# Three row subtractions moved to GpSimd, and suffix sums taken as accumulated fp32r products

## The chip, the cores and the metric

One Trainium2 chip, all eight cores, one launch. Core c computes rows 128c to 128c+127 of the sequence. The cores do not talk to each other: what a core needs of earlier rows it computes again from the earlier tiles of x. The metric is the device time in microseconds (us) of the slowest core.

## The reference, cut to what matters

One layer works on x (1024 rows of 1024) in three sub-layers, each with a norm before and after: a token mixer, a cross-attention to 256 memory rows, and a SwiGLU feed-forward. Only one part of the token mixer, the gated linear attention, is touched here:

```python
loga = log_sigmoid(a_lr @ w_gate_up + b_gate) / GATE_TAU      # (rows, 4 heads x 64)
cum = cumsum(loga, within a chunk of 64 rows)
k_dec = k * exp(cum_end - cum)                                # decay to the end of the chunk
u_c = k_dec^T v                                               # per chunk and head, 64 x 128
state = exp(cum_end) * state + u_c                            # over the chunks, read at each chunk's end
o_t = q_t^T state
```

What a row of k weighs in a later state is thus k times the exponential of the sum of all log gates that come after that row: a suffix sum over rows.

## The kernel before, in words

**The state from earlier tiles.** Each core has its own tile of 128 rows (tile 0) and up to seven earlier tiles (tiles 1 to 7, going backwards in time; a core that has fewer gets zeros). For every tile it computes keys and gate inputs from the normed rows (`keys`), turns the gate columns (`turn_gate`, `gate_rows`), multiplies them by the gate weights (`gate`), takes the log sigmoid (VectorE `gate` and `gate_sum`, ScalarE `gate_exp` and `gate_ln`), forms the sums of all log gates that come later (`suffix` on TensorE), exponentiates them (`decays`), and multiplies the keys by that (`kdec`). Instead of forming values of an earlier tile, the kernel adds the outer product of its raw rows and its weighted keys, over all seven tiles, in four PSUM banks (`outer`), and applies the value weights once afterwards.

**Two fp32r parts for each number.** Products run in fp32r, and precision is kept by splitting both factors: a high part (a rounded copy) and a low part (the number less its high part). `three` issues high by high, low by high and high by low. ScalarE makes most high parts (`split_half`, lines 606 and 608), VectorE the low ones (lines 924 and 926), so every weight slab of 128x2048 passes through both engines before TensorE uses it. An x slab holds a tile twice: its first 1024 columns are the turned tile (for `keys`), its last 1024 the rows (for `outer`). `rows_lo` of VectorE makes the low part of the rows: one subtraction of 128x1024 for a tile, written over the raw data.

**Suffix sums.** The chain in `suffix` is one fp32 product for a tile: a triangular mask times `loga`. From tile 2 on the running total of all tiles between must be added. It is put into row 0 of `loga` before the product: ScalarE copies row 0 of the last sums (`first_sums`, line 671), GpSimd saves row 0 of the last log gates and adds both (`total`, lines 533 and 540), and the mask `later_and_total` has ones in its row 0.

**The order.** Each engine runs a list written out by hand, with semaphores between. Steps i = 0 to 10 (`STEPS`) run as a software pipeline: in step i TensorE does the keys of tile i, the gate of tile i-1, the suffix sums of tile i-2 and the outer product of tile i-3. In step 8 the keys are replaced by the q projection, in steps 9 and 10 by the two slabs of the v projection (`values`). VectorE does in step i: `kdec(i-3)`, `gate_rows(i-1)`, in steps 8 to 10 `rows_lo(i-4)`, then `kdec_lo(i-3)`, `gate_sum(i-2)`, `gate(i-1)`, in steps 7 to 10 two pieces of `memory_lo`, and from step 7 on the low parts of slab i (`split`). ScalarE does `decays(i-3)`, `gate_exp(i-2)`, `first_sums(i-3)`, two `memT_hi`, `kdec_hi(i-3)`, `gate_ln(i-2)`, the high parts of slab i, and then the high part of the rows of slab i-3. `outer(i)` waits for `kd_lo_ready` and for the low part of slab i-1. SP's DMA list reloads a slab's place when TensorE counts it as used (`slab_used`); GpSimd issues no DMA.

Z (the gate product), and from tile 2 on the suffix sums, lie in PSUM bank 6; the turned gate columns (AT) in bank 7.

Of the kernel before, what the change touches and what calls it, by code (L numbers as in the profile page):

```python
# [25 lines left out]
P = 128  # L26
# [62 lines left out]
def build(nc, x_tiles, x_own, opening, mem, mem_t, weights, w_ffn_c, w_gate, ln_vectors,  # L89
# [16 lines left out]
    DVE_TILES = (1, 2)  # L106
    assert D == 1024 and MT == 2

    ctx = ExitStack()
    with ctx:  # L110
# [86 lines left out]
        loga = place("loga", [P, 2, KW], F32, gate_at + 13 * K)  # L197
# [3 lines left out]
        row_gates = place("row_gates", [P, 2, KW], F32, post_at)  # L201
# [3 lines left out]
        row_sums = place("row_sums", [P, KW], F32, mem_row_at)  # L205
# [8 lines left out]
        later = sbuf("later", [P, P])  # L214
        later_in_chunk = sbuf("later_in_chunk", [P, P])
        later_and_total = sbuf("later_and_total", [P, P])
        inchunk = sbuf("inchunk", [P, 2])
# [4 lines left out]
        aT = sbuf("aT", [P, 2, P], F32R)  # L222
        decay = sbuf("decay", [P, 4])
# [75 lines left out]
        row_kept, row_sums_read, total_ready = sem("row_kept"), sem("row_sums_read"), sem("total_ready")  # L299
# [14 lines left out]
        y_squared, y_scaled, x_ready = sem("y_squared"), sem("y_scaled"), sem("x_ready")  # L314
        y_half, y_first, y_log = sem("y_half"), sem("y_first"), sem("y_log")
# [162 lines left out]
        def _(pool):  # L478
            pool.memset(ident[:, :], 0.0).then_inc(consts, 1)
            pool.memset(later[:, :], 1.0).then_inc(consts, 1)  # L480
            pool.memset(later_in_chunk[:, :], 1.0).then_inc(consts, 1)
            pool.memset(later_and_total[:, :], 1.0).then_inc(consts, 1)
            pool.memset(inchunk[:, :], 0.0).then_inc(consts, 1)
            pool.memset(a_rows[:, :, :], 0.0).then_inc(consts, 1)
            pool.memset(half[:, :], -0.5).then_inc(consts, 1)
            pool.memset(eps[:, :], EPS).then_inc(consts, 1)
            pool.wait_ge(consts, 8)
# [3 lines left out]
            pool.affine_select(out=later[:, :], in_=later[:, :], compare_op=ALU.is_gt, fill=0.0,  # L491
                               base=0, pattern=[[-1, P]], channel_multiplier=1).then_inc(consts, 1)
            pool.affine_select(out=later_in_chunk[:, :], in_=later_in_chunk[:, :], compare_op=ALU.is_gt, fill=0.0,
                               base=0, pattern=[[-1, P]], channel_multiplier=1).then_inc(consts, 1)
            pool.affine_select(out=later_and_total[:, :], in_=later_and_total[:, :], compare_op=ALU.is_gt, fill=0.0,
                               base=0, pattern=[[-1, P]], channel_multiplier=1).then_inc(consts, 1)

            pool.memset(a_rows[:, :, GATE_PASS[0] + RANK:GATE_PASS[1] + RANK + 1:GATE_PASS[1]], 1.0).then_inc(consts, 1)
            pool.wait_ge(consts, 13)

            pool.memset(later_and_total[0:1, :], 1.0).then_inc(consts, 1)
            pool.memset(inchunk[0:CHUNK, 0:1], 1.0).then_inc(consts, 1)
            pool.wait_ge(consts, 15)
            pool.memset(inchunk[CHUNK:P, 1:2], 1.0).then_inc(consts, 1)
            pool.wait_ge(consts, 16)
            pool.memset(later_in_chunk[CHUNK:P, 0:CHUNK], 0.0).then_inc(consts_done, 1)
# [8 lines left out]
            norms = [0]  # L515

# [11 lines left out]
            def total(i):  # L528

                if i < TILES - 1:  # L530

                    pool.wait_ge(gate_l, i + 1)
                    pool.tensor_tensor(out=row_gates[0:1, i % 2, :], in0=zm[0:1, i % 2, :], in1=za[0:1, i % 2, :],
                                       op=ALU.subtract).then_inc(row_kept, 1)
                if i >= 2:
                    pool.wait_ge(row_kept, i - 1)
                    pool.wait_ge(row_sums_read, i - 1)
                    pool.wait_ge(loga_ready, i + 1)

                    pool.tensor_tensor(out=loga[0:1, i % 2, :], in0=row_sums[0:1, :],  # L540
                                       in1=row_gates[0:1, (i - 1) % 2, :], op=ALU.add).then_inc(total_ready, 1)
# [28 lines left out]
        def _(act):  # L570
# [98 lines left out]
            def first_sums(i):  # L669

                nc.scalar.activation(row_sums[0:1, :], suffix_sums(i)[0:1, :], ACT.Copy).then_inc(row_sums_read, 1)

# [62 lines left out]
            for i in range(1, STEPS):  # L735
# [5 lines left out]
                if 1 <= i - 3 < TILES - 1:  # L741
                    first_sums(i - 3)
# [167 lines left out]
        def _(dve):  # L910
# [52 lines left out]
            def gate(i):  # L963
                dve.wait_ge(z_done, i + 1)
                if i >= 2:
                    dve.wait_ge(loga_ready, i - 1)
                if i >= 3:

                    dve.wait_ge(row_kept, i - 2)
# [91 lines left out]
            for i in range(1, STEPS):  # L1061
# [5 lines left out]
                if NPRE < i < NPRE + 4:  # L1067
                    rows_lo(i - 4)
# [581 lines left out]
```

## Time and profile before

| what | value |
|---|---|
| runs | 309.57, 309.26, 296.79 us; median 309.26 |
| profiled execution | 296.73 us |
| its span, slowest core (core 1) | 295.0 us |
| spans of the eight cores | 294.1 to 295.0 us |
| TensorE busy, in the span | 281.6 us (95%) |
| VectorE busy | 240.9 us (82%) |
| ScalarE busy | 229.0 us (78%) |
| GpSimd busy | 21.5 us (7%) |
| mean granted TensorE clock, by core | 0.987 to 0.997 of 2.4 GHz |

The span goes from the first to the last instruction of the slowest core; 1.7 us of the profiled execution lie around it. The table counts an engine as busy from an instruction's start to its end, and TensorE's ends are modelled and overlap. How dense TensorE really is, is read from how many products start in a stretch. PE is TensorE, PEld its weight loads, DVE is VectorE, ACT ScalarE, POOL GpSimd.

### The profile page before, as it was taken

The page shows a single profiled execution, that of the slowest core. Times are in us where ns is not written, and L with a number is a line of the kernel's source. Part 1 is how long each engine was busy: PE and PEld are TensorE (multiplying, and loading weights), DVE is VectorE, ACT ScalarE, POOL GpSimd, SP SyncE. Part 2 cuts the span into 40 slices and gives each one's busy share as a digit, 9 for nine tenths or more (in the row PEclk, how much of TensorE's full clock was granted, in tenths as well). Part 3 has the DMA queues.
Part 4 walks back from the last instruction along what each step waited for, and adds up shares of the span by engine and source line. Part 5 has one row for each costly group of instructions (what it writes and reads, how often), then busy time and mean ns, then how long its engine had stood idle before and what let it go on. Part 6 is the DMA issues. An engine that isn't in the chain of part 4 may idle for free.

```text
span 295.0 us, 4358 instructions; the slowest of 8 cores (294.1 to 295.0 us)
## 1 busy us (share of the span) xinstructions
PE 281.6 (95%) x1622; PEld 246.3 (84%) x1622; DVE 240.9 (82%) x328; ACT 229.0 (78%) x368; POOL 21.5 (7%) x48
## 2 busy tenths in 40 slices
PE   4799999999999999999999999999999999999992
PEld 4699899888897799899888889878888888888881
DVE  1667887899978999777997875959999979998923
ACT  3679999998969998559955755879999678986712
POOL 3000224231001200011000000010000000000000
PEclk9999999999999999999999999999999999999998
DMA  7999996433589999998899499999999999999402
GB/s 171 295 324 322 347 311 221 142 144 142 197 241 285 299 348 352 281 338 301 281 293 342 137 269 322 292 325 308 327 343 246 343 333 345 329 350 334 187 0 71
DMA packets 13830, 79.94 MB, mean 271 GB/s; under 512 B 1520, under 2 KB 1904, under 8 KB 6512
## 3 DMA queue, kind: packets, MB, share of 16 engines
q1 hardware_dynamic: 13808, 79.65, 83.4%
q8 instruction: 13, 0.21, 0.3%
q14 instruction: 9, 0.07, 0.1%
HBM read 79.12 MB, written 0.52 MB: 270 GB/s over the span
## 4 chain that ended last, share of the span: by engine, by line
PE 68%; DVE 8%; ACT 4%; issue 2%; DVEq 0%; ACTq 0%
PE ps L1228 22%; PE ps L1229 22%; PE ps L1230 22%; DVE low L926 4%; PE ps L1394 3%; ACT high L608 1%; DVE low L924 1%; DVE memT_lo L999 1%; DVE res L1021 1%; DVE ybuf L1015 0%; ACT L813 0%; ACT sq_junk L590 0%; DVE mix L1127 0%; DVE kd_lo L1006 0%; ACT state L805 0%
## 5 line engine op out<-in xcount | busy, mean ns | idle before, releaser
L926 DVE SCALAR_TENSOR_TENSOR low<-raw,open_raw,high 128x512 fp32r<-128x512 f32 (+3 forms) x80 | 71.7, 959 | 7.0 <-ACT high L608 7.0
L924 DVE TENSOR_TENSOR low<-raw,high 128x1024 fp32r<-128x1024 f32 x55 | 65.4, 1229 | 6.3 <-ACT high L606 5.8
L1228 PE MATMUL ps<-high,actT_hi 128*128 128x512 f32 (+1 forms) x184 | 70.1, 381 | 0.2 <-DVE low L926 0.2
L1229 PE MATMUL ps<-high,actT_lo 128*128 128x512 f32 (+1 forms) x184 | 69.2, 376 | 0.0
L608 ACT ACTIVATE high<-raw,open_raw 128x512 fp32r<-128x512 f32 (+3 forms) x80 | 64.9, 884 | 4.9 <-PE ps L1230 2.9
L606 ACT ACTIVATE high<-raw 128x1024 fp32r<-128x1024 f32 x53 | 53.1, 1053 | 12.2 <-DMA raw<-in_weights 12.2
L1230 PE MATMUL ps<-low,actT_hi 128*128 128x512 f32 (+1 forms) x144 | 54.4, 378 | 0.0
L1228 PEld LDWEIGHTS ps<-high,actT_hi 128*128 128x128 f32 x184 | 34.6, 188 | 7.1 <-issue 0.6
L1229 PEld LDWEIGHTS ps<-high,actT_lo 128*128 128x128 f32 x184 | 34.6, 188 | 6.0
L1230 PEld LDWEIGHTS ps<-low,actT_hi 128*128 128x128 f32 x144 | 27.0, 188 | 5.2
L926 DVE SCALAR_TENSOR_TENSOR low_extra<-raw_extra,open_raw,high 128x1024 fp32r<-128x1024 f32 (+1 forms) x20 | 22.3, 1174 | 0.3 <-ACT high L608 0.3
L608 ACT ACTIVATE high<-raw_extra,open_raw 128x1024 fp32r<-128x1024 f32 (+1 forms) x20 | 20.1, 1059 | 1.4 <-PE ps L1230 1.3
L1228 PE MATMUL ps<-wka_hi,high 128*128 128x272 f32 x56 | 18.2, 325 | 0.6 <-DVE low L1049 0.6
L1228 PE MATMUL ps<-memT_hi,high 128*128 128x256 f32 x64 | 18.4, 287 | 0.2 <-DVE low L924 0.2
L1228 PE MATMUL ps<-kd_hi,high 128*128 128x256 f32 x56 | 17.4, 311 | 0.9 <-DVE kd_lo L1006 0.8
L1230 PE MATMUL ps<-memT_lo,high 128*128 128x256 f32 x64 | 18.1, 283 | 0.0
L1229 PE MATMUL ps<-memT_hi,low 128*128 128x256 f32 x64 | 18.1, 283 | 0.0
L1228 PE MATMUL ps<-high,hT_hi 128*128 128x512 f32 x44 | 17.2, 391 | 0.0
L1230 PE MATMUL ps<-wka_lo,high 128*128 128x272 f32 x56 | 17.2, 307 | 0.0
L1229 PE MATMUL ps<-wka_hi,low 128*128 128x272 f32 x56 | 17.2, 307 | 0.0
L1229 PE MATMUL ps<-high,hT_lo 128*128 128x512 f32 x44 | 17.1, 389 | 0.0
L1230 PE MATMUL ps<-kd_lo,high 128*128 128x256 f32 x56 | 15.8, 282 | 0.0
(218 smaller groups left out, 576.5 us busy)
## 6 DMA issues: line engine op xcount, KB each, us to landing
raw<-in_weights SPq DMA_DIRECT2D x46, 1024.0 KB, 11.6
raw_extra<-in_weights SPq DMA_DIRECT2D x10, 1024.0 KB, 11.2
raw<-in_x_tiles SPq DMA_DIRECT2D x13, 512.0 KB, 16.8
raw_extra<-in_w_ffn_c SPq DMA_DIRECT2D x4, 768.0 KB, 12.7
raw<-in_w_ffn_c SPq DMA_DIRECT2D x4, 768.0 KB, 13.9
open_raw<-in_opening SPq DMA_DIRECT2D x3, 400.0 KB, 7.2
mem_raw<-in_mem SPq DMA_DIRECT2D x1, 1024.0 KB, 20.2
memT_raw<-in_mem_t SPq DMA_DIRECT2D x1, 1024.0 KB, 20.4
```

The source lines that it names most:

```text
L606: ins = nc.scalar.activation(hi_of(s)[:, cs], raw_of(s)[:, cs], ACT.Copy)
L608: ins = nc.scalar.activation(hi_of(s)[:, cs], raw_of(s)[:, cs], ACT.Copy, scale=g)
L924: ins = nc.vector.tensor_tensor(lo_of(s)[:, cs], raw_of(s)[:, cs], hi, ALU.subtract)
L926: ins = nc.vector.scalar_tensor_tensor(out=lo_of(s)[:, cs], in0=raw_of(s)[:, cs], scalar=g, in1=hi, op0=ALU.mult, op1=ALU.subtract)
L999: nc.vector.scalar_tensor_tensor(out=memT_lo[:, k, :], in0=memT_raw[:, k, :], scalar=col["mem"][:, k:k + 1], in1=memT_hi[:, k, :].bitcast( ...
L1021: nc.vector.scalar_tensor_tensor(out=res[:, qs], in0=ybuf[:, qs], scalar=rstd_y[:, n:n + 1], in1=res[:, qs], op0=ALU.mult, op1=ALU.add).th ...
L1228: nc.tensor.matmul(dst, fh, mh, start=first, stop=False, skip_group_check=True)
L1229: nc.tensor.matmul(dst, fl, mh, start=False, stop=False, skip_group_check=True)
L1230: return nc.tensor.matmul(dst, fh, ml, start=False, stop=last, skip_group_check=True)
L1394: ins = nc.tensor.transpose(ps[:, TBANK[name][part], k * P:(k + 1) * P], src[:, (first + k) * P:(first + k + 1) * P], ident[:, :])
```

## The change

Two things are done.

1. The low parts of the rows of slabs 4, 5 and 6 (tiles 5, 6 and 7) are made by GpSimd: a `tensor_tensor` subtraction of 128x1024, with its own semaphore `pool_lo_ready`, for which `outer` waits. VectorE's `rows_lo` in steps 8, 9 and 10 goes.
2. The suffix sums are accumulated in PSUM bank 6 over the tiles. For tile i, two products with the mask `rest` add what tile i-1 had not yet put in, and two with the mask `later` add tile i: each pair is the high and the low part of the log gates, all in fp32r. VectorE makes these parts in `gate_sum`: the log gates (now written over `zm`), a rounded copy `lg_hi`, and the difference `lg_lo`, each behind a wait for the one before. `first_sums` (ScalarE) and `total` (GpSimd) go. Z moves to bank 7, and `turn_gate` therefore waits for `z_read`.

The masks are built in fp32 by GpSimd and rounded to fp32r by one copy at the head of VectorE's list.

```diff
+    POOL_ROWS = (4, 5, 6)
...
-        Z, AT, DEC = ps[:, 6, 0:KW], ps[:, 7, 0:P], ps[:, 7, P:P + 4]
+        Z, AT, DEC = ps[:, 7, KW:2 * KW], ps[:, 7, 0:P], ps[:, 0, KW:KW + 4]
 
         def suffix_sums(i):
 
-            return ps[:, 0, 0:KW] if i < 2 else ps[:, 6, KW:2 * KW]
+            return ps[:, 0, 0:KW] if i == 0 else ps[:, 6, 0:KW]
...
+            def rows_lo(s):
+
+                pool.wait_ge(x_hi_ready, s + 1)
+                pool.tensor_tensor(out=lo_of(s)[:, D:2 * D], in0=raw_of(s)[:, D:2 * D],
+                                   in1=hi_of(s)[:, D:2 * D].bitcast(F32), op=ALU.subtract).then_inc(pool_lo_ready, 1)
+                pool.wait_ge(pool_lo_ready, POOL_ROWS.index(s) + 1)
...
-            for i in range(1, TILES):
-                total(i)
-                if i == 4:
-                    pool.wait_ge(mem_squared, MT)
-                    rsqrt(rstd_mem[:, :], ss_mem[:, :]).then_inc(mem_rstd, 1)
+            pool.wait_ge(mem_squared, MT)
+            rsqrt(rstd_mem[:, :], ss_mem[:, :]).then_inc(mem_rstd, 1)
+            pool.wait_ge(mem_rstd, 1)
+            for s in POOL_ROWS:
+                rows_lo(s)
...
-                if 1 <= i - 3 < TILES - 1:
-                    first_sums(i - 3)
...
             def gate_sum(i):
                 dve.wait_ge(gate_l, i + 1)
 
+                nc.vector.tensor_tensor(zm[:, i % 2, :], zm[:, i % 2, :], za[:, i % 2, :],
+                                        ALU.subtract).then_inc(loga_ready, 1)
+                dve.wait_ge(loga_ready, i + 1)
+
                 if i >= 2:
-                    dve.wait_ge(suf_done, i - 1)
-                nc.vector.tensor_tensor(loga[:, i % 2, :], zm[:, i % 2, :], za[:, i % 2, :],
-                                        ALU.subtract).then_inc(loga_ready, 1)
+                    dve.wait_ge(suf_done, i if i > 2 else 1)
+                nc.vector.tensor_copy(lg_hi[:, i % 2, :], zm[:, i % 2, :]).then_inc(lg_hi_ready, 1)
+                dve.wait_ge(lg_hi_ready, i + 1)
+                nc.vector.tensor_tensor(lg_lo[:, i % 2, :], zm[:, i % 2, :], lg_hi[:, i % 2, :].bitcast(F32),
+                                        ALU.subtract).then_inc(lg_lo_ready, 1)
...
+            dve.wait_ge(consts_done, 1)
+            nc.vector.tensor_copy(masks[:, :], masks_f32[:, :]).then_inc(masks_ready, 1)
...
-                if NPRE < i < NPRE + 4:
-                    rows_lo(i - 4)
...
                 if i:
                     pe.wait_ge(aT_ready, i)
-                if i == 2:
-                    pe.wait_ge(decay_ready, 1)
+                    pe.wait_ge(z_read, i)
                 nc.tensor.transpose(AT, a_rows[:, i % 2, :], ident[:, :]).then_inc(a_turned, 1)
...
             def suffix(i):
 
+                def sums(mask, j, first):
+                    nc.tensor.matmul(suffix_sums(i), masks[:, mask], lg_hi[:, j % 2, :], start=first, stop=False,
+                                     skip_group_check=True)
+                    return nc.tensor.matmul(suffix_sums(i), masks[:, mask], lg_lo[:, j % 2, :], start=False,
+                                            stop=True, skip_group_check=True)
+
                 if i >= 2:
 
-                    pe.wait_ge(z_read, min(i + 2, TILES))
-                if i:
                     pe.wait_ge(suf_read, i)
+                    sums(rest, i - 1, False)
+                pe.wait_ge(lg_lo_ready, i + 1)
...
-                    if i >= 2:
-
-                        pe.wait_ge(total_ready, i - 1)
-                    ins = nc.tensor.matmul(suffix_sums(i), (later if i == 1 else later_and_total)[:, :], lg, start=True,
-                                           stop=True)
+                    ins = sums(later, i, i == 1)
                 ins.then_inc(suf_done, 1)
...
-                    pe.wait_ge(x_lo_ready, i)
+                    if i - 1 in POOL_ROWS:
+                        pe.wait_ge(pool_lo_ready, i - POOL_ROWS[0])
+                    else:
+                        pe.wait_ge(x_lo_ready, i)
```

## Rows read from the trace of the kernel before

**Rows 1.** Page, part 1: busy us (share of the span) and instructions.
```profile
PE 281.6 (95%) x1622; PEld 246.3 (84%) x1622; DVE 240.9 (82%) x328; ACT 229.0 (78%) x368; POOL 21.5 (7%) x48
```

**Rows 2.** Windows: stretch, length, busy us (instructions) by engine, clock, DMA share, GB/s.
```profile
40.00:50.00 10.00, 10.00 (x82) 9.89 (x81) 7.77 (x15) 9.79 (x24) 4.18 (x5) 1.00 0.79 258
60.00:80.00 20.00, 19.61 (x122) 17.08 (x121) 19.96 (x34) 17.94 (x36) 3.58 (x4) 1.00 0.43 158
103.00:150.00 47.00, 46.98 (x306) 43.16 (x307) 41.64 (x46) 36.64 (x46) 1.65 (x4) 1.00 0.95 312
```

**Rows 3.** Waits: who waited for whom, us in total, times, longest.
```profile
DVE actT_lo L1028 <- ACT actT_hi L714: 7.4, 4, 4.7
PE ps L1408 <- POOL later_in_chunk L506: 3.8, 1, 3.8
PEld ps L1228 <- DVE kd_lo L1006: 2.2, 5, 0.5
```

**Rows 4.** Chain that ended last, 59 to 69 us: start, us on it, what.
```profile
59.26 0.40 DVE kd L991
59.85 0.32 DVE low L924
60.91 0.41 DVE kd_lo L1006
62.02 0.42 DVE za L971
63.16 0.47 DVE memT_lo L999
63.63 2.65 DVE low L926 x4
66.28 0.40 DVE kd L991
67.73 0.42 DVE kd_lo L1006
68.20 0.39 PE ps L1228
```

**Rows 5.** Timeline of GpSimd and VectorE where they meet: start, us, engine, line.
```profile
39.18 0.75 POOL L533 TENSOR_TENSOR row_gates<-zm,za 1x256 f32<-1x256 f32 x1 [4.38 <-ACT za L658]
39.25 0.97 DVE L979 TENSOR_TENSOR loga<-zm,za 128x256 f32<-128x256 f32 x1
60.49 1.76 POOL L533 TENSOR_TENSOR row_gates<-zm,za 1x256 f32<-1x256 f32 x1 [5.23 <-ACT za L658]
62.22 0.73 POOL L540 TENSOR_TENSOR loga<-row_sums,row_gates 1x256 f32<-1x256 f32 x1
62.36 0.87 DVE L999 SCALAR_TENSOR_TENSOR memT_lo<-memT_raw,open_raw,memT_hi 128x256 fp32r<-128x256 f32 x1
```

**Rows 6.** Timeline of ScalarE in steps 7 and 8: start, us, engine, line.
```profile
59.69 0.42 ACT L678 ACTIVATE kd_hi<-kd 128x256 fp32r<-128x256 f32 x1
62.77 1.04 ACT L606 ACTIVATE high<-raw 128x1024 fp32r<-128x1024 f32 x1
```

**Rows 7.** Groups by line and shape: busy us, mean ns of one; idle before.
```profile
L924 DVE TENSOR_TENSOR low<-raw,high 128x1024 fp32r<-128x1024 f32 x13 | 16.3, 1254 | 0.8 <-ACT high L606 0.5 <-issue 0.2
L961 DVE CAST aT<-ps 128x128 fp32r<-128x128 f32 x8 | 2.3, 290 | 2.8 <-PE ps L1272 2.6
L1641 POOL MEMSET const-float32-0.0<- 128x1 f32 x1 | 0.1, 98 | 0.3 <-issue 0.3
```

**Rows 8.** Timeline of TensorE around one suffix product.
```profile
41.57 0.60 PE L1307 MATMUL ps<-loga,later_and_total 128*128 128x256 f32 x2
42.12 0.28 PE L1229 MATMUL ps<-kd_hi,low 128*128 128x256 f32 x1
```

**Rows 9.** Windows of core 3, where its clock fell; columns as in Rows 2.
```profile
6.74:10.15 3.41, 1.66 (x12) 1.42 (x11) 1.33 (x3) 1.41 (x4) 0.00 (x0) 1.00 0.89 249
10.15:13.57 3.42, 2.27 (x11) 2.11 (x10) 3.14 (x8) 3.31 (x8) 0.00 (x0) 0.50 1.01 335
```

More of the change, by code:

```diff
@@ L196, in build @@
         za = place("za", [P, 2, KW], F32, gate_at + 11 * K)
-        loga = place("loga", [P, 2, KW], F32, gate_at + 13 * K)
+        lg_hi = place("lg_hi", [P, 2, KW], F32R, gate_at + 13 * K)
         e_sb = place("e_sb", [P, 2, KW], F32, own_at + 4 * K)
@@ L200, in build @@
         post_at = region(4 * K)
-        row_gates = place("row_gates", [P, 2, KW], F32, post_at)
+        lg_lo = place("lg_lo", [P, 2, KW], F32R, post_at)
         kdec_own = place("kdec_own", [P, KW], F32, post_at + 2 * K)
@@ L213, in build @@
         ident = sbuf("ident", [P, P])
[L214 to L217, printed above, removed]
         wg_raw = place("wg_raw", [P, KW], F32, own_at + 8 * K)
@@ L222, in build @@
         aT = sbuf("aT", [P, 2, P], F32R)
+        masks_f32 = place("masks_f32", [P, 3 * P + 2], F32, mem_at)
+        masks = sbuf("masks", [P, 3 * P + 2], F32R)
+        rest, later_in_chunk, later, inchunk = [slice(0, P), slice(P, 2 * P), slice(2 * P, 3 * P),
+                                                slice(3 * P, 3 * P + 2)]
         decay = sbuf("decay", [P, 4])
@@ L479, in _ @@
             pool.memset(ident[:, :], 0.0).then_inc(consts, 1)
[L480 to L483, printed above, removed]
+            pool.memset(masks_f32[:, rest], 0.0).then_inc(consts, 1)
+            pool.memset(masks_f32[:, 1 * P:3 * P], 1.0).then_inc(consts, 1)
+            pool.memset(masks_f32[:, inchunk], 0.0).then_inc(consts, 1)
@@ L484, in _ @@
             pool.memset(a_rows[:, :, :], 0.0).then_inc(consts, 1)
+            pool.memset(eps[:, :], EPS).then_inc(consts, 1)
             pool.memset(half[:, :], -0.5).then_inc(consts, 1)
-            pool.memset(eps[:, :], EPS).then_inc(consts, 1)
-            pool.wait_ge(consts, 8)
+            pool.wait_ge(consts, 7)
             pool.affine_select(out=ident[:, :], in_=ident[:, :], compare_op=ALU.not_equal, fill=1.0,
                                base=0, pattern=[[-1, P]], channel_multiplier=1).then_inc(consts, 1)
-            pool.affine_select(out=later[:, :], in_=later[:, :], compare_op=ALU.is_gt, fill=0.0,
+            pool.affine_select(out=masks_f32[:, rest], in_=masks_f32[:, rest], compare_op=ALU.is_gt, fill=1.0,
@@ L492, in _ @@
                                base=0, pattern=[[-1, P]], channel_multiplier=1).then_inc(consts, 1)
[L493 to L496, printed above, removed]
+            for mask in (later_in_chunk, later):
+                pool.affine_select(out=masks_f32[:, mask], in_=masks_f32[:, mask], compare_op=ALU.is_gt, fill=0.0,
+                                   base=0, pattern=[[-1, P]], channel_multiplier=1).then_inc(consts, 1)
@@ L505, in _ @@
-            pool.wait_ge(consts, 16)
-            pool.memset(later_in_chunk[CHUNK:P, 0:CHUNK], 0.0).then_inc(consts_done, 1)
+            pool.memset(masks_f32[CHUNK:P, 3 * P + 1:3 * P + 2], 1.0).then_inc(consts, 1)
+            pool.wait_ge(consts, 14)
+            pool.memset(masks_f32[CHUNK:P, P:P + CHUNK], 0.0).then_inc(consts_done, 1)
             pool.wait_ge(consts_done, 1)
@@ new lines, in suffix @@
+                pe.wait_ge(lg_lo_ready, i + 1)
+                if i == 0:
+                    pe.wait_ge(masks_ready, 1)
+                    sums(later_in_chunk, 0, True)
+                    for pr in range(2):
+                        cs = slice(pr * P, (pr + 1) * P)
+                        nc.tensor.matmul(DEC[:, 2 * pr:2 * pr + 2], lg_hi[:, 0, cs], masks[:, inchunk],
+                                         start=True, stop=False, skip_group_check=True)
+                        ins = nc.tensor.matmul(DEC[:, 2 * pr:2 * pr + 2], lg_lo[:, 0, cs], masks[:, inchunk],
+                                               start=False, stop=True, skip_group_check=True)
+                else:
+                    ins = sums(later, i, i == 1)
@@ L1407, in _ @@
             for _ in range(6):
-                nc.tensor.matmul(ps[:, 7, KW:KW + P], later[:, :], ident[:, :], start=True, stop=True)
+                nc.tensor.matmul(ps[:, 7, KW:KW + P], ident[:, :], ident[:, :], start=True, stop=True)
             first, second = range(0, KT // 2), range(KT // 2, KT)
@@ L1472, in _ @@
             pe.wait_ge(aT_ready, TILES)
-            pe.wait_ge(decay_ready, 1)
+            pe.wait_ge(z_read, TILES)
             project("u", act_T, [(U_, 0, CW)], 4)
```

43 lines of the change are left out of this document (7 added, 36 removed).

## The prediction, made before the changed kernel was run

> **What bounds the kernel now.** I read the busy shares first: TensorE 95%, VectorE 82%, GpSimd 7% [rows 1]. That average hides two regimes, which the windows show by their counts. From 40 to 50 us TensorE starts 82 products in 10 us, one per 0.122 us, and VectorE is busy 7.8 of 10 [rows 2]: TensorE bounds, and fp32r products of 256 or 272 columns set the pace. From 60 to 80 us VectorE is busy 19.96 of 20 us while TensorE loses 0.4 us [rows 2]. Here both are full, and VectorE has no idle time to give. After 103 us TensorE is busy 46.98 of 47 us [rows 2], so what is late by then is not won back.
>
> The waits then say where VectorE holds TensorE: five waits for `kd_lo`, 2.2 us in all, the longest 0.5 [rows 3]. The chain of waits shows the same from inside: from 59 to 68 us it runs through VectorE alone, `kd`, the rows' low part, `kd_lo`, the gate, two `memT_lo`, four slab pieces, the next `kd` and `kd_lo`, then TensorE's outer product at 68.20 [rows 4]. So a microsecond added to VectorE's list between 59 and 75 us is nearly a microsecond of the end, and one taken away is worth only what TensorE waits there.
>
> The last view is the timeline where GpSimd and VectorE meet. VectorE's subtraction of 128x256 takes 0.41 alone (`kd_lo`, same form [rows 4]) and 0.97 when GpSimd's began 0.07 us before it; it ends 0.29 us after GpSimd's end (40.22 against 39.93). A `memT_lo` needs 0.47 alone [rows 4] and 0.87 behind a GpSimd subtraction, ending 0.28 after it [rows 5]. But `za`, which reads PSUM, keeps its 0.42 beside GpSimd [rows 4, 5]. The other way round, a GpSimd subtraction that comes while VectorE runs one two-input operation behind the other takes 1.76 instead of 0.73 [rows 5]. So a VectorE operation with two SBUF inputs and a GpSimd one exclude each other; the later one waits.
>
> **The change, part by part.**
>
> *Products.* An fp32 suffix product costs TensorE 0.43 us: from its start at 41.57 to the second product behind it at 42.12, less one product of 0.12 [rows 8]. Four fp32r products cost 4 x 0.122 = 0.49. For tiles 2 to 7 that is 6 x 0.06 = +0.4 us; tiles 0 and 1 need two products in place of one, 0.24 for 0.43, -0.2 each. Together 0.0.
>
> *Rounding and splitting.* `gate_sum` gets a rounded copy and a subtraction. The subtraction is `kd_lo`'s form, 0.42 [rows 4]. The copy of 128x256 is bounded by 0.29 (a cast of half the columns out of PSUM [rows 7]) and 0.42; I take 0.29, since it has one input. Together with both waits +0.72 on VectorE, for each of eight tiles. In steps 2 to 7 VectorE's idle 2.2 us in 10 [rows 2] cover it, and without that cover it would be 6 x 0.72 = 4.3 us. In steps 8 and 9 nothing covers it: +0.72 each. On the other side, the meetings with `total` go: 0.87 - 0.47 = 0.40 in each of these steps.
>
> *`first_sums` and `total` gone.* ScalarE comes to `kd_hi` earlier; TensorE can get back at most its longest wait there, 0.5 [rows 3]. I take 0.3. New waits: `turn_gate` for `z_read` stands behind a half of the keys, some 1.5 us after that read, and queues nothing; `suffix` waits for `lg_lo` with the outer product's second half behind it, and the `total` that it waited for took longer than copy and subtraction (0.73 after a delayed 0.97 [rows 5]).
>
> *Masks.* GpSimd is done with constants at 3.8 us, VectorE's first work waits until 4.7 [rows 3]. The copy of 386 columns fits in those 0.9 us: nothing. Without that cover it would cost under 0.7.
>
> *Rows by GpSimd.* VectorE loses three subtractions of 1.25 us [rows 7]. What does GpSimd need for 128x1024? No row has it. Above: 4 x 0.73 = 2.92 [rows 5]. Below: VectorE's own 1.25. I take 2.6, nearest to GpSimd's own row, with its fixed part at the 0.10 of an almost empty instruction [rows 7]: 4 x 0.63 + 0.10.
>
> The Trainium skill, "GPSIMD Engine Reference", section "Performance versus the Vector engine", states 4497 ns for such an operation of 2048 fp32 elements; half of it is an estimate of 2.25 us, and the sum below would be about 1.1 us less, near 300.0.
>
> Tile 5: the high part is there early (VectorE took its low part at 59.85 without waiting for it [rows 4]), but VectorE's list holds the port until `kd` ends at 59.66. GpSimd then runs to 62.26, and `kd_lo` ends 0.29 later, 62.55 for 61.32: **+1.2**.
>
> Tile 6: its high part ends at 63.81 [rows 6], as VectorE is in the PSUM-read gate operations (late by 1.2 + 0.7). GpSimd runs to 66.41; the first `memT_lo`, due at about 64.4, ends at 66.70 instead of 64.87: +1.83. From `kd`'s end to `kd_lo` there were 1.05 us with the rows' subtraction between; now only `kd_hi` (0.42 [rows 6]) with its handoffs lies there, 0.5: -0.55. With +0.72 - 0.40: **+1.6**.
>
> Tile 7: the high part comes while VectorE runs its four slab pieces back to back (2.65 [rows 4]); GpSimd gets in as `kd` ends, and holds 2.6 + 0.29 - 0.42 = 2.47 where 1.05 stood: +1.4. With +0.72 - 0.40: **+1.7**.
>
> Sum: 1.2 + 1.6 + 1.7 - 0.3 + 0.0 = +4.2 to 4.5, say 4.3, and the profiled execution's 296.73 becomes **301.0 us**, 1.5% more. With GpSimd's 2.92 it is 302.0, with 1.25 about 297. That execution agrees with the lowest of the runs shown (296.79); their median, 309.26, lies 4.2% above it, and I forecast against the former.
>
> **Rivals.**
>
> *Not slower: the port is not lost.* If GpSimd's long operation lets VectorE through, or is about as short as VectorE's, the three subtractions leave a full engine. With 1.25 the terms are -0.1, +0.2 and +0.4, less 0.3: 296.9. With no exclusion at all, `kd_lo` of tile 5 comes 0.7 earlier, each later step gains 0.2, and `kd_hi` 0.3: 295.3. It cannot be much below: TensorE's waits for `kd_lo` are 2.2 us in all. For it: no row shows a long GpSimd operation. Against it: three meetings in rows 5, in both directions. It decides if GpSimd's operation takes under 1.3 us. Chance 0.24.
>
> *Slower by over 2%: TensorE's clock falls.* Between the outer product of tile 5 (62.55 + 24 x 0.122 + 0.5 = 66.0) and the v products, which need half of a slab's low part (66.70 + 0.40 + 2.65 / 2 = 68.4), TensorE idles 2.4 us. On core 3 a stretch with only 1.66 us of busy TensorE was followed by 3.42 us at 0.50 of 2.4 GHz, that is 1.2 [rows 9]. Such a fall costs 1.7 us of product time, one twice as long 3.4; with a part of it inside waits that are there anyway I take +2.5, 303.5. It decides once that gap is one piece and not several. Against it: the clock stood at 1.00 from 40 us on through every wait. Chance 0.2.
> The Trainium skill, "TensorE: Matmul & The Clock Gate", Part 1, says that an idle TensorE is gated down to half rate until it has been busy again; core 3's rows agree.
>
> *The products are not what they say.* If the new products ran at the fp32 pace, 4 x 0.43 - 0.43 = 1.3 us per tile, six tiles would give +7.7: 304 with VectorE unburdened, more with it. Against it: every fp32r product of this form already runs at 0.122 [rows 2]. Chance 0.03.
>
> **How the numbers follow.** Forecast 0.5, clock 0.2, port 0.24, products 0.03, and 0.03 for something faster that I do not see. The prediction is the likeliest, 301.0; its own range is 299.0 to 302.5. The range 295.0 to 305.0 takes in the port and clock cases. Two per cent, about what a measurement of this kernel can tell from no change, is 5.9 us: slower than 302.7 is most of the clock case (0.17), the product case (0.03) and a sixth of the forecast (0.08), 0.28; faster than 290.8 is 0.03; within, 0.69.
>
> **What would show it.** GpSimd's three subtractions in the timeline: 2.3 to 2.9 us each, with VectorE's `kd_lo` or `memT_lo` stretched to end 0.3 us after them. The outer product of tile 5 at about 62.5 instead of 61.3, that of tile 6 near 71, that of tile 7 later still; TensorE idle 2 us ahead of the v products; no change in spacing from 103 us on. Wrong if GpSimd's operations take under 1.3 us, if VectorE's two-input operations run at their usual lengths beside them, or if the waits for `kd_lo` shrink.

## The result, and the profile after

The changed kernel is slower: the ratio of the runs that can be compared is **1.0188, 95% interval [1.0163, 1.0213]**, that is 302.09 and 302.11 us against 296.35 and 296.79. The medians over all runs, 314.57 and 309.26 us, hold executions in which the cores of a die showed a lower clock, and the comparison leaves those out. The profiled execution took 302.09 us with a span of 300.1 on core 4, the slowest core, which is shown below.

Part 1 of the page, busy us (share of the span) and instructions by engine; it answers [rows 1]:

```profile
PE 279.0 (93%) x1634; PEld 244.4 (81%) x1634; DVE 246.5 (82%) x342; ACT 227.5 (76%) x362; POOL 19.0 (6%) x37
```

GpSimd is busy less than before, and VectorE 5.6 us more, though three subtractions of 1.25 us left it. An engine that waits for a port counts as busy, and so do the new copies and subtractions: in the runs below that make only one part of the change, VectorE's busy time is 243.2 (split products alone) and 243.7 us (rows alone). The windows (stretch, length, then busy us and instructions of PE, PEld, DVE, ACT, POOL, the granted clock, DMA share, GB/s) answer [rows 2]:

```profile
40.00:50.00 10.00, 10.00 (x85) 10.00 (x84) 8.02 (x17) 9.54 (x22) 1.18 (x2) 1.00 0.88 273
60.00:80.00 20.00, 14.72 (x97) 13.01 (x96) 18.85 (x28) 12.75 (x26) 6.99 (x4) 1.00 0.39 132
103.00:150.00 47.00, 46.59 (x308) 42.58 (x308) 42.84 (x53) 38.59 (x52) 3.69 (x6) 1.00 0.97 308
```

The loss stands between 60 and 80 us: TensorE is busy 14.72 us where it was 19.61. Ahead of it and behind it TensorE is as full as before. The waits from 40 to 103 us (who waited for whom: us in total, times, longest), against the third row of [rows 3]:

```profile
PE ps L1214 <- DVE low L909: 5.0, 3, 2.6
PEld ps L1214 <- DVE low L909: 1.9, 1, 1.9
PEld ps L1214 <- DVE kd_lo L992: 1.3, 1, 1.3
PE ps L1214 <- DVE kd_lo L992: 1.1, 1, 1.1
```

From 30 us on, the stretch of all the `kd_lo` waits in [rows 3], there are two of them instead of five: the weight loads' go from 2.2 to 1.7 us in all, the products' from 0.8 to 1.3. The large ones are new: products that wait for the low part of a weight slab. (The smallest of the three, 0.80 us at 57.47, also stands in the run with the split products alone; the other two are shown below.) Why these parts are late is in the timeline of GpSimd and VectorE, [rows 5] of before (start, us, engine, line, operation; in brackets the idle time ahead and what ended it):

```profile
57.55 4.00 POOL L517 TENSOR_TENSOR low<-raw,high 128x1024 fp32r<-128x1024 f32 x1 [12.53 <-ACT high L595]
57.63 0.88 DVE L909 SCALAR_TENSOR_TENSOR low<-raw,open_raw,high 128x256 fp32r<-128x256 f32 x2
...
58.82 0.48 DVE L977 SCALAR_TENSOR_TENSOR kd<-k_sb,rstd,e_sb 128x256 f32<-128x256 f32 x1
59.79 2.05 DVE L992 TENSOR_TENSOR kd_lo<-kd,kd_hi 128x256 fp32r<-128x256 f32 x1 [0.28 <-ACT kd_hi L663]
...
63.61 2.39 POOL L517 TENSOR_TENSOR low<-raw,high 128x1024 fp32r<-128x1024 f32 x1 [2.05 <-ACT high L595]
63.67 2.61 DVE L985 SCALAR_TENSOR_TENSOR memT_lo<-memT_raw,open_raw,memT_hi 128x256 fp32r<-128x256 f32 x1
66.60 0.74 DVE L909 SCALAR_TENSOR_TENSOR low<-raw,open_raw,high 128x512 fp32r<-128x512 f32 x1
...
73.78 0.75 DVE L909 SCALAR_TENSOR_TENSOR low<-raw,open_raw,high 128x512 fp32r<-128x512 f32 x1
74.03 2.74 POOL L517 TENSOR_TENSOR low<-raw,high 128x1024 fp32r<-128x1024 f32 x1 [8.03 <-ACT high L595]
74.45 2.87 DVE L909 SCALAR_TENSOR_TENSOR low<-raw,open_raw,high 128x512 fp32r<-128x512 f32 x1
78.20 0.42 DVE L992 TENSOR_TENSOR kd_lo<-kd,kd_hi 128x256 fp32r<-128x256 f32 x1 [0.48 <-ACT kd_hi L663]
```

Each of the three GpSimd subtractions meets one VectorE operation with two SBUF inputs and holds it: `kd_lo` 2.05 instead of 0.42, a `memT_lo` 2.61 instead of 0.47, a slab piece 2.87 instead of 0.74. Each ends 0.28 to 0.55 us after GpSimd's. The three stalls are 1.63 + 2.14 + 2.13 = 5.90 us; the three subtractions that VectorE no longer makes were 3 x 1.25 = 3.76.

TensorE's side of the same (idle time ahead in brackets):

```profile
61.89 0.39 PE L1214 MATMUL ps<-kd_hi,high 128*128 128x256 f32 x1 [1.12 <-DVE kd_lo L992]
68.14 0.47 PE L1214 MATMUL ps<-high,actT_hi 128*128 128x512 f32 x1 [2.64 <-DVE low L909]
70.73 0.39 PE L1216 MATMUL ps<-low,actT_hi 128*128 128x512 f32 x1
70.95 0.28 PE L1214 MATMUL ps<-kd_hi,high 128*128 128x256 f32 x1
77.37 0.50 PE L1214 MATMUL ps<-high,actT_hi 128*128 128x512 f32 x1 [1.52 <-DVE low L909]
```

The three idle stretches follow the three stalls. The outer product of tile 6 starts right behind the v products, without idle time of its own. The chain of waits (start, us on it, what) goes through VectorE up to the last of these products, where in [rows 4] it reached TensorE at 68.20:

```profile
63.67 3.00 DVE memT_lo L985 x2
66.67 2.65 DVE low L909 x4
...
73.12 4.21 DVE low L909 x3
...
77.37 0.50 PE ps L1214
```

To compare kernels I use the spacing of TensorE's own milestones, because the start of the first outer product moves by some tenths of a microsecond from one execution to the next. o1 to o7 are the starts of the outer products of tiles 1 to 7 (their first `kd_hi`, `high` product), K0 is the first product with `memT_hi`. Each entry is the median over the eight cores of the difference in us, in the profiled execution, so the columns add up only nearly:

```
                                  o1->o4 o4->o5 o5->o6 o6->o7 o7->K0  o1->K0  K0->end
before                             20.44   7.68   6.83   6.14  28.68   69.78   192.24
after                              19.92   8.93  10.45   6.58  28.95   74.80   192.33
split products alone               19.92   8.05   7.22   6.43  28.67   70.30   191.92
GpSimd rows alone                  20.44   8.55   9.59   6.89  28.58   74.03   192.04
split products, unread GpSimd      19.92   9.54   8.22   8.07  28.69   74.44   192.01
after, one row by GpSimd           19.91   8.05   7.22   8.19  28.58   71.96   191.95
after, rows in four pieces         19.93   9.65   7.83   7.32  29.02   73.75   191.95
split products, memory later       19.92   7.55   6.43   6.20  28.87   68.97   192.24
before, memory later               20.45   7.54   6.41   6.04  28.87   69.30   192.06
after, memory later                19.92   8.40   8.30   7.01  29.22   72.86   192.11
```

From o1 to K0 the change costs 5.02 us, and from K0 to the end 0.09: what was lost by 80 us was not won back, and nothing was added.

### The profile page after: what moved, and what is told of

Its sections match the earlier page's. It is cut to its first block, busy times and chain, and to the rows that moved or that the text cites. A ratio compares the mean times of both kernels' runs of the same rounds, so it can differ in the third digit from the quotient of the medians.

```text
span 300.1 us, 4361 instructions; the slowest of 8 cores (299.2 to 300.1 us)
## 1 busy us (share of the span) xinstructions
PE 279.0 (93%) x1634; PEld 244.4 (81%) x1634; DVE 246.5 (82%) x342; ACT 227.5 (76%) x362; POOL 19.0 (6%) x37
## 4 chain that ended last, share of the span: by engine, by line
PE 66%; DVE 11%; ACT 4%; issue 3%; DVEq 0%; ACTq 0%
PE ps L1214 21%; PE ps L1215 21%; PE ps L1216 21%; DVE low L909 5%; PE ps L1381 3%; DVE memT_lo L985 1%; ACT high L597 1%; DVE res L1007 1%; DVE ybuf L1001 0%; ACT L796 0%; DVE zm L957 0%; ACT kd_hi L663 0%; DVE low L907 0%; ACT sq_junk L579 0%; DVE kd_lo L992 0%
## 5 line engine op out<-in xcount | busy, mean ns | idle before, releaser
L909 DVE SCALAR_TENSOR_TENSOR low<-raw,open_raw,high 128x512 fp32r<-128x512 f32 (+3 forms) x80 | 73.8, 986 | 7.5 <-ACT high L597 7.4
L907 DVE TENSOR_TENSOR low<-raw,high 128x1024 fp32r<-128x1024 f32 x52 | 61.2, 1221 | 4.2 <-ACT high L595 4.1
L1214 PE MATMUL ps<-wka_hi,high 128*128 128x272 f32 x56 | 17.3, 309 | 0.4 <-DVE low L1037 0.4
L1214 PE MATMUL ps<-kd_hi,high 128*128 128x256 f32 x56 | 16.1, 288 | 1.3 <-DVE kd_lo L992 1.3
L1216 PE MATMUL ps<-wka_lo,high 128*128 128x272 f32 x56 | 16.5, 294 | 0.0
L1215 PE MATMUL ps<-wka_hi,low 128*128 128x272 f32 x56 | 16.5, 294 | 0.0
```

The lines of the kernel that those rows point to most:

```text
L907: ins = nc.vector.tensor_tensor(lo_of(s)[:, cs], raw_of(s)[:, cs], hi, ALU.subtract)
L909: ins = nc.vector.scalar_tensor_tensor(out=lo_of(s)[:, cs], in0=raw_of(s)[:, cs], scalar=g, in1=hi, op0=ALU.mult, op1=ALU.subtract)
L1214: nc.tensor.matmul(dst, fh, mh, start=first, stop=False, skip_group_check=True)
L1215: nc.tensor.matmul(dst, fl, mh, start=False, stop=False, skip_group_check=True)
L1216: return nc.tensor.matmul(dst, fh, ml, start=False, stop=last, skip_group_check=True)
```

## The experiments

### Split products alone, and GpSimd's rows alone

The change has two parts. The first run keeps the split suffix products and gives the rows back to VectorE:

```
-    POOL_ROWS = (4, 5, 6)
+    POOL_ROWS = ()
...
+                if NPRE < i < NPRE + 4:
+                    rows_lo(i - 4)
```

> The changed kernel with the rows' low parts of all tiles on VectorE again; only the suffix sums by split fp32r products stay. Theory P (GpSimd's subtractions hold the SBUF port and VectorE stands): GpSimd has no long operation left, so the loss goes. Up to tile 4's outer product the gain of 0.5 us stays, steps 8 and 9 pay 0.72 - 0.40 on VectorE each: 296.5 us, 296.0 to 297.3, ratio to the kernel before about 1.000. Rival S (the rounding and splitting in VectorE's full stretch is what costs): 0.72 us and its waits in each step stay, 299 to 302, ratio 1.01 to 1.02.

Measured: one execution that can be compared, 297.39 us, beside 295.5 to 297.3 of the kernel before on the same chip; no ratio. o1 to K0 is 0.52 longer than before: 0.52 gained by o4, then 0.37, 0.39 and 0.29 lost at tiles 5, 6 and 7. Its VectorE around tile 5, by the timeline:

```profile
59.82 1.22 DVE L907 TENSOR_TENSOR low<-raw,high 128x1024 fp32r<-128x1024 f32 x1
60.95 0.42 DVE L992 TENSOR_TENSOR kd_lo<-kd,kd_hi 128x256 fp32r<-128x256 f32 x1
```

The low part of the row is back (1.22) and `kd_lo` is at its own 0.42. The second run is the kernel before with the rows given to GpSimd and nothing else; `total` stays on GpSimd, with a row's subtraction behind it:

```
+    POOL_ROWS = (4, 5, 6)
...
             for i in range(1, TILES):
                 total(i)
+                if i >= 5:
+                    rows_lo(i - 1)
...
-                if NPRE < i < NPRE + 4:
-                    rows_lo(i - 4)
...
-                    pe.wait_ge(x_lo_ready, i)
+                    if i - 1 in POOL_ROWS:
+                        pe.wait_ge(pool_lo_ready, i - POOL_ROWS[0])
+                    else:
+                        pe.wait_ge(x_lo_ready, i)
```

> The kernel before with only the rows of slabs 4 to 6 moved to GpSimd; the fp32 suffix products and the running total in row 0 stay. Theory P: the three stalls are there without the splitting: about +1.2, +1.3 and +1.4 us at the outer products of tiles 5, 6 and 7, and a little more where GpSimd's running total now stands behind the long subtraction; 300.5 us, 299.5 to 302, ratio 1.010 to 1.018. Rival S: VectorE is relieved of 3 x 1.25 us and nothing is added to it: 295 to 296.5, ratio 0.995 to 1.000.

Measured: 300.0 us, ratio 1.012 [1.0091, 1.015]; o1 to K0 4.25 longer. Four of its rows in the timeline:

```profile
57.66 3.67 POOL L549 TENSOR_TENSOR low<-raw,high 128x1024 fp32r<-128x1024 f32 x1 [2.96 <-ACT high L618]
59.57 2.04 DVE L1018 TENSOR_TENSOR kd_lo<-kd,kd_hi 128x256 fp32r<-128x256 f32 x1 [0.28 <-ACT kd_hi L690]
63.60 2.61 DVE L1011 SCALAR_TENSOR_TENSOR memT_lo<-memT_raw,open_raw,memT_hi 128x256 fp32r<-128x256 f32 x1
73.69 2.87 DVE L938 SCALAR_TENSOR_TENSOR low<-raw,open_raw,high 128x512 fp32r<-128x512 f32 x1
```

The same three operations are held for the same times without any split product in the kernel. The two parts cost 0.52 + 4.25 = 4.77 us of the 5.02: nearly all of the loss comes with GpSimd's rows.

### The port, or a result that comes late?

In both kernels with GpSimd's rows TensorE also needs GpSimd's result. In the changed kernel it was there 0.29, 4.62 and 1.85 us before `kd_lo`, which the same outer product needs (GpSimd ends at 61.55, 66.00 and 76.77, `kd_lo` at 61.84, 70.62 and 78.62), so it was not what came last. To take it out altogether, this run keeps the rows on VectorE and lets GpSimd do three operations of the same tile size at the same places, a multiplication by one that nobody waits for:

```
-            for s in POOL_ROWS:
-                rows_lo(s)
+            for n, s in enumerate((4, 5, 6)):
+                pool.wait_ge(x_hi_ready, s + 1)
+                pool.tensor_tensor(out=res[:, :], in0=res[:, :], in1=one[:, 0:1].broadcast_to([P, D]),
+                                   op=ALU.mult).then_inc(pool_lo_ready, 1)
```

> As the run with the rows back on VectorE, but GpSimd makes three products of 128x1024 (this core's own rows of x times one, written back unchanged) at the times of the three subtractions, and nobody waits for them until long after. Theory P: the operations take 2.4 us or so each and VectorE's two-input operations stand for them although no result is wanted, on top of VectorE's own three subtractions: 301 to 304 us, ratio 1.015 to 1.025. Rival L (TensorE only waits for GpSimd's late low parts; VectorE is free beside it): as without them, 296.0 to 297.3, ratio 1.000.

Measured: 301.73 and 302.34 us, ratio 1.019 [1.0141, 1.0238]; o1 to K0 4.14 longer than with the split products alone. GpSimd and VectorE in the timeline of core 4, the slowest:

```profile
57.24 1.91 POOL L538 TENSOR_TENSOR res<-res,one 128x1024 f32<-128x1024 f32 x1 [12.54 <-ACT high L599]
57.31 2.11 DVE L913 SCALAR_TENSOR_TENSOR low<-raw,open_raw,high 128x256 fp32r<-128x256 f32 x1
64.91 1.89 POOL L538 TENSOR_TENSOR res<-res,one 128x1024 f32<-128x1024 f32 x1 [5.77 <-ACT high L599]
64.91 2.45 DVE L913 SCALAR_TENSOR_TENSOR low<-raw,open_raw,high 128x512 fp32r<-128x512 f32 x1
74.05 2.16 POOL L538 TENSOR_TENSOR res<-res,one 128x1024 f32<-128x1024 f32 x1 [7.24 <-ACT high L599]
74.37 2.38 DVE L913 SCALAR_TENSOR_TENSOR low<-raw,open_raw,high 128x512 fp32r<-128x512 f32 x1
```

A GpSimd operation that nothing depends on holds VectorE for 1.63, 1.71 and 1.64 us, 4.98 in all, and the end moves with it: on this core o1 to K0 is 4.99 longer. On six of the other cores the first two meetings fell on other operations and cost less, hence the median of 4.14. A late result of GpSimd is not needed for the loss; the meeting with VectorE is enough. The Trainium skill, "SBUF — State Buffer", section "Who interferes with whom", says that a VectorE instruction with two SBUF inputs contends with a GpSimd instruction that reads SBUF, and that the later of them is blocked for the whole of the other; these six rows agree, and the first point of the last section has rows in which the later one was not blocked.

### One row by GpSimd

If each meeting has its own price, one row must cost one meeting. Only slab 6 stays with GpSimd:

```
-    POOL_ROWS = (4, 5, 6)
+    POOL_ROWS = (6,)
...
+                if NPRE < i < NPRE + 3:
+                    rows_lo(i - 4)
```

> The changed kernel with GpSimd making the low part of slab 6 alone; VectorE makes those of slabs 4 and 5. Theory P (each GpSimd subtraction costs VectorE its own length in stalls): up to tile 6's outer product like the run with all rows back, then one stall of about 2.1 us less the subtraction that it replaces (net of the wait for kd_hi 0.55): +1.5 us to that run, 298.2 us, 297.3 to 299.2, ratio to the kernel before 1.004 to 1.009. Rival N (one operation hides in the slack and only three together cost): as the run with all rows back, ratio 0.999 to 1.003.

Measured: one execution that can be compared, 298.84 us; no ratio. o1 to K0 is 1.66 longer than with the split products alone, and the whole of it lies between o6 and o7 (8.19 against 6.43); up to o6 the spacings are those of the split products alone. So the losses are local, one per meeting. That run's single VectorE slab piece that meets GpSimd takes 2.88.

### The same rows in four pieces

A whole-instruction lock suggests short instructions. GpSimd's subtraction becomes four of 128x256:

```
+                for n in range(4):
+                    cs = slice(D + n * KW, D + (n + 1) * KW)
+                    pool.tensor_tensor(out=lo_of(s)[:, cs], in0=raw_of(s)[:, cs],
+                                       in1=hi_of(s)[:, cs].bitcast(F32), op=ALU.subtract).then_inc(pool_lo_ready, 1)
+                    pool.wait_ge(pool_lo_ready, 4 * POOL_ROWS.index(s) + n + 1)
```

> The changed kernel with each GpSimd subtraction cut into four of 128x256. If the port is held for one instruction (theory P), each piece takes 0.6 to 0.75 us by itself, no VectorE operation beside one is longer than its own length plus 0.75, and VectorE's operations go in between; the summed stall stays near 2 us per tile unless the pieces wait behind VectorE, and the outer products still need the last piece: 299.5 to 302 us, ratio 1.008 to 1.019. Rival H (the port is held from the first piece to the last, or shared): VectorE operations of 2 us and more stay, time as in the changed kernel; or none is stretched, and the time falls to 297.

Measured: 300.46 us, ratio 1.0142 [1.011, 1.0173]; o1 to K0 1.05 shorter than with whole rows. The first row in the timeline:

```profile
58.15 2.32 POOL L519 TENSOR_TENSOR low<-raw,high 128x256 fp32r<-128x256 f32 x1 [12.57 <-ACT high L597]
60.36 0.42 DVE L994 TENSOR_TENSOR kd_lo<-kd,kd_hi 128x256 fp32r<-128x256 f32 x1 [0.28 <-ACT kd_hi L665]
60.55 0.83 POOL L519 TENSOR_TENSOR low<-raw,high 128x256 fp32r<-128x256 f32 x1
60.70 0.96 DVE L959 TENSOR_TENSOR zm<-zm,za 128x256 f32<-128x256 f32 x1
61.46 0.79 POOL L519 TENSOR_TENSOR low<-raw,high 128x256 fp32r<-128x256 f32 x1
61.70 0.70 DVE L965 CAST lg_hi<-zm 128x256 fp32r<-128x256 f32 x1
62.43 0.90 DVE L967 TENSOR_TENSOR lg_lo<-zm,lg_hi 128x256 fp32r<-128x256 f32 x1
```

`kd_lo` slips through where one piece ends and the next begins, at its own 0.42, but the three operations behind it are each held for 0.4 to 0.55 us. The single long stall became several short ones, but GpSimd's four pieces now wait in turn for VectorE, 4.90 us from the first to the last, and TensorE stands for the last one (idle time ahead in brackets):

```profile
63.20 0.35 PE L1216 MATMUL ps<-kd_hi,high 128*128 128x256 f32 x1 [1.85 <-POOL low L519]
...
78.36 0.35 PE L1216 MATMUL ps<-kd_hi,high 128*128 128x256 f32 x1 [0.79 <-POOL low L519]
```

So here, unlike with whole rows, GpSimd's late result does set the outer products of tiles 5 and 7: o4 to o5 is 9.65, longer than the 8.93 with whole rows, and the gain comes behind it (o5 to o7 15.15 against 17.03). By the spacing a fifth of the loss was bought back; the intervals of the two ratios overlap.

### VectorE's list is what is full

If VectorE's order of work between 55 and 80 us sets the end, moving work out of that stretch must shorten the kernel, whoever makes the rows. The eight `memT_lo` operations are not needed before K0. Three runs move them behind the outer products, into two places where VectorE waits; the edit is the same in all:

```
-                if i - 1 in MEM_TURN:
-                    memory_lo(i - 1 - MEM_TURN[0])
...
+            memory_lo(0)
+            memory_lo(1)
             dve.wait_ge(s_read, HEADS)
...
+            memory_lo(2)
+            memory_lo(3)
             dve.wait_ge(sv_read, 1)
```

Applied to the split products alone:

> As the run with the rows back on VectorE, with the four pairs of memT_lo moved from steps 7 to 10 to behind the low parts of the first u slab and ahead of the gating norm, where VectorE waits for ScalarE. It tests that VectorE's list is what sets TensorE's starts between 57 and 75 us. Theory P: 0.8 us less per step there, TensorE's waits ahead of the outer products of tiles 5 to 7 go (1.0 to 1.5 us): 295.3 us, 294.8 to 296.2, ratio 0.995 to 0.998. Rival: TensorE is the bound there already and the moved work is late for the memory keys: 296.5 to 298.

Measured: 295.49 us, ratio 0.9972 [0.9952, 0.9992]; o1 to K0 0.81 shorter than before, 1.33 shorter than without the move. The window answers the second row of [rows 2], and the group of `memT_lo` gives its count, least, median and largest duration in ns, and when the first and the last start:

```profile
60.00:80.00 20.00, 19.94 (x134) 18.12 (x133) 19.45 (x34) 18.33 (x35) 0.00 (x0) 1.00 0.49 161
...
L985 DVE SCALAR_TENSOR_TENSOR memT_lo<-memT_raw,open_raw,memT_hi x8: 479/479/480, 82.3 to 90.1; 128x256 fp32r<-128x256 f32 x8
```

TensorE loses 0.06 us between 60 and 80 where the kernel before lost 0.39. Is that the split products' doing? The same move in the kernel before:

> The kernel before with the memT_lo pairs moved out of steps 7 to 10, as in the run of that name with split products. If VectorE's list between 57 and 75 us is the bound in the kernel before too, 0.8 us per step go from it and TensorE's waits for kd_lo with them: 295.3 us, 294.8 to 296.2, ratio 0.994 to 0.998. If the gain of the other run came from the split products (no running total to wait for), there is none here: 296.0 to 297, ratio 0.999 to 1.001.

Measured: 295.9 us, ratio 0.9979 [0.9961, 0.9997]; o1 to K0 0.48 shorter than before. Both are faster than the kernel before, by 0.2 to 0.3%, and so than the changed one; their intervals overlap: the gain belongs to the move, and no difference in time between them is shown. And in the changed kernel:

> The changed kernel with the memT_lo pairs moved out of steps 7 to 10, GpSimd's three subtractions kept. Theory P: VectorE's list, stalls included, sets TensorE's starts, so 0.8 us less per step is won there, 2.0 to 3.0 us in all, while GpSimd's port time falls on the slab pieces instead: 299.3 us, 298.5 to 300.5, ratio 1.007 to 1.013. Rival L (the lateness of GpSimd's low parts sets the outer products' starts): 301.3 to 302.5, ratio 1.016 to 1.020.

Measured: 299.35 to 300.97 us, ratio 1.0139 [1.0073, 1.0205]; o1 to K0 1.94 shorter than in the changed kernel and 3.08 longer than before. The move takes a `memT_lo` out of a meeting, but GpSimd then meets other operations: on core 5, the slowest, a slab piece of 256 columns (2.58 us), one of 512 (2.88) and `kd` (2.62 for its own 0.47). By the spacing the loss shrinks and stays. The ratio lies just above the range expected and under the rival's, and its interval takes in both; the rival is out by the waits, since on that core no product of TensorE waits for GpSimd's low part.

## Why the prediction was right or wrong

**What was compared.** The sum of 301.0 was made against the profiled execution of 296.73, and against it 302.09 is a miss of 1.1 us, inside the forecast's own range. The median of all runs, 314.57, lies outside the range of 295 to 305. The step that failed for that number is the base: the prediction noted that the median before, 309.26, lay 4.2% above the lowest run, forecast against the lowest, and gave the executions above it no term in the sum and no part of the range. Three of the five executions of the changed kernel took 314.57 to 334.03 us. Of the sum itself, the term for tile 6 failed.

**The sign and the mechanism.** A loss within 2%, by way of the port: the split-products, rows-alone and unread-GpSimd runs show it. The interval reaches to 1.0213, so 2% itself is not excluded. The working gave +4.3; o1 to K0 lost 5.0.

**Products, 0.0: right.** TensorE around the suffix products of one tile, against [rows 8]:

```profile
41.18 0.28 PE L1271 MATMUL ps<-lg_hi,masks 128*128 128x256 f32 x1
...
41.54 0.28 PE L1273 MATMUL ps<-lg_lo,masks 128*128 128x256 f32 x1
41.66 0.29 PE L1214 MATMUL ps<-kd_hi,high 128*128 128x256 f32 x1
```

Four fp32r products take 0.48 us from the first to the next outer product; 0.49 was forecast. The rival of an fp32 pace is out.

**Masks, nothing: right.** VectorE's copy ran from 3.60 to 3.96 us, and its next operation waited for ScalarE until 5.24.

**Splitting, +0.72 each: right in size, cover misjudged by one step.** The copy's and the subtraction's groups (count, least, median and largest ns, first and last start) are at the forecast 0.29 and 0.42:

```profile
L963 DVE CAST lg_hi<-zm x8: 293/294/296, 24.7 to 71.0; 128x256 fp32r<-128x256 f32 x8
L965 DVE TENSOR_TENSOR lg_lo<-zm,lg_hi x8: 425/426/426, 25.0 to 71.3; 128x256 fp32r<-128x256 f32 x8
```

With both waits, the next operation starts 1.12 us after the log gates' subtraction (61.76 to 62.88) where it started 0.34 after (61.24 to 61.58): +0.78. For tiles 6 and 7 the forecast net was 0.72 - 0.40 = 0.32; the split products alone lost 0.39 and 0.29. But "in steps 2 to 7 VectorE's idle time covers it" was wrong at its end: tile 5's spacing grew by 0.37 there too.

**`first_sums` and `total` gone, -0.3:** -0.52 by o4, in both kernels with the split products. Right in sign, 0.2 too small; 0.38 of it lies between o3 and o4. Which of the things that went made it was not tried apart.

**GpSimd's subtraction, 2.6 us:** 2.39 where it starts at once. The Trainium skill, "GPSIMD Engine Reference", section "Performance versus the Vector engine", gave an estimate of 2.25; the measurement is 6% above it, nearer than the 2.6 taken from [rows 5].

**Tile 5, +1.2: the sum right, by two misses that cancel.** It was +1.25. GpSimd did wait until `kd` ended: `kd` ends at 59.30, GpSimd's at 61.55, 2.25 apart, and `kd_lo` ends 0.29 later, as forecast. This alone is 0.87 (the rows-alone run), less than 1.2 since GpSimd was shorter; the other 0.37 is the splitting that was thought covered.

**Tile 6, +1.6: the mechanism right, the size wrong. This is the term that failed.** On cores 3 and 4, where the clock stood still, o5 to o6 grew by 2.2 us (core 4: 70.95 - 61.89 = 9.06, against 6.83). The stall of `memT_lo` was 2.14 instead of 1.83. I had `memT_lo` due 0.6 us after GpSimd's start; it came 0.06 after, and so met nearly the whole of the operation. With the splitting's 0.39 and the shorter gap between `kd` and `kd_lo` (0.48 in place of 1.05, as forecast) that makes 2.14 - 0.57 + 0.39 = 1.96. The rest is a new wait that I saw but did not put into the sum: I forecast the v products at 68.4 and TensorE idle ahead of them; they started at 68.14, 2.64 us idle. But the outer product of tile 6 stands behind them in TensorE's queue. `kd_lo` was done at 70.62; the outer product began at 70.95, when the v products had been issued. TensorE's order, not `kd_lo`, had the last word there. From the end of `kd_lo` to the product that is 0.33 us, where it was 0.06 before, and 1.96 + 0.27 is the 2.2.

**Tile 7, +1.7: the size right by luck, the place wrong.** On cores 3 and 4 it was +1.8 (7.92 against 6.13 or 6.14). I let GpSimd in "as `kd` ends"; it got in between the third and the fourth slab piece, and held that piece for 2.13. So its hold did not hide `kd_hi`: the 0.48 of idle VectorE ahead of `kd_lo` at 78.20 comes on top. With the gap ahead of `kd_lo` shrunk as in tile 6 and the splitting's 0.29, 2.13 - 0.57 + 0.29 = 1.85. This outer product, too, began behind the v products, at 78.87, when `kd_lo` had been done for 0.25.

**Behind o7: nearly right.** K0 to the end is unchanged, as forecast. o7 to K0 grew by 0.27 in the changed kernel and not in the runs with one part alone. In the changed kernel TensorE waits for a slab's low part at 104.32 (0.17 us idle), a wait that those two runs do not show; what makes that part late is open.

**The clock rival: its condition came true, its price did not.** The gap ahead of the v products was one piece, and on six of the eight cores the granted clock then fell to 0.5, that is 1.2 of 2.4 GHz. Two windows of core 5 against two of core 4:

```profile
66.00:67.00 1.00, 0.00 (x0) 0.00 (x0) 1.00 (x3) 0.00 (x0) 0.00 (x0) 1.00 0.87 188
67.00:70.40 3.40, 2.74 (x7) 2.21 (x8) 2.91 (x6) 1.13 (x3) 0.00 (x0) 0.52 0.64 248
```

```profile
66.00:67.00 1.00, 0.00 (x0) 0.00 (x0) 1.00 (x3) 0.00 (x0) 0.00 (x0) 1.00 0.50 49
67.00:70.40 3.40, 2.26 (x10) 1.93 (x11) 2.92 (x6) 0.65 (x3) 0.00 (x0) 1.00 0.82 277
```

On core 5 the outer product of tile 6 followed that of tile 5 after 10.45 us, on core 4 after 9.06. But the next one came 6.58 and 7.92 later: VectorE set it, and TensorE's 1.4 us came out of idle time: ahead of the second half of the v products core 4 idled 1.52, core 5 0.18. From o5 to o7 all eight cores took 16.98 to 17.03. I priced the fall at +2.5 as if TensorE bounded there; with VectorE as the bound it cost nothing at o7.

**The port rival ("not lost"):** out. Its point of decision was a GpSimd operation under 1.3 us.

Of the other signs that I named, TensorE idle ahead of the v products and the unchanged spacing after 103 us came as written. One sign of being wrong came in part: the waits for `kd_lo` shrank in number and in the weight loads (2.2 to 1.7 us), though not in the products. The mechanism stood all the same, since two of the three stalls reached TensorE by way of a slab's low part, which the prediction had in its text as the idle time ahead of the v products but not among the waits to watch.

## What to carry to other kernels

Moving a two-input elementwise operation from a full VectorE to GpSimd frees VectorE only if the operations beside it are not held. In this kernel those that read PSUM kept their time (`za`, 0.42 in [rows 4, 5]), those with two SBUF inputs were held, and so was a copy with one; three moved operations of 1.25 us came back as three stalls of 1.6 to 2.1. Work that VectorE can do later, in a stretch where it waits anyway, was the better thing to move: it was worth 0.2 to 0.3% here, with no second engine. When a stall is priced, follow the queue of the engine that waits: the work behind the stalled product is late too, even where its own operands are ready.

## What the runs showed of the hardware that I had not expected

- **Who gets the port between back-to-back operations is not settled.** GpSimd's first subtraction in the changed kernel shows 4.00 us from 57.55, 1.6 more than the 2.39 of the second: slab pieces that began after it, and `kd`, ran at their own 0.48, and only `kd_lo` was held. The rows-alone run shows the same (3.67). Yet the unread GpSimd operation got in at once beside the same kind of pieces on two cores, core 4 among them (57.24, 1.91, with a piece held to 2.11), and waited on the other six in the same execution (3.49 or 3.50). In the changed kernel with the memory moved, the subtraction itself got in at once on core 5 (2.62) and waited on the other seven (3.45 or 3.46). So neither the operation nor the program decides it. That the later of the two is blocked does not hold for the starts that the profile shows, and no run here tells what does decide.
- **A copy with one SBUF input is held too.** In the run with pieces the rounded copy `lg_hi` (128x256, SBUF to SBUF) took 0.70 beside GpSimd, against its own 0.29. I had given it no meeting because it has one input. The Trainium skill, "SBUF — State Buffer", section "Who interferes with whom", says that copies and casts can enter a mode that uses the shared ports; the row agrees with that.
- **GpSimd's time was not the same for two operations of one size.** 128x1024 took 2.39 as a subtraction of two full tiles and 1.89 as a multiplication by one broadcast column. Operation and operands differ both, and which of them makes it is open.
- **A fall of the clock can be free.** On six cores the granted clock fell to 0.5 during the v products, and the outer product behind them came 10.43 to 10.67 us after o5, not 9.06 or 9.08 as on the two that kept 1.00. Yet from o5 to the next one, o7, all eight took 17.0 us, since TensorE waited for VectorE there.
